# A two-layer trunk on one core: the order of conditioning groups, first norm, filters and gate projections

### What is the reference?

```python
for i in range(DEPTH):
    mod_x = jax.nn.silu(c) @ w_ada[i] + b_ada[i]          # 1024 -> 6 * 1024
    mod_c = jax.nn.silu(c_ctx) @ w_ada[i] + b_ada[i]
    sx, sc = split(mod_x, 6), split(mod_c, 6)             # shift, scale, gate; twice
    hx = rmsnorm(x, norm_mix[i]) * (1.0 + sx[1]) + sx[0]
    hc = rmsnorm(ctx, norm_mix[i]) * (1.0 + sc[1]) + sc[0]
    yc, yx = mixer(hc, hx, ...)                           # layer 0: retention || hyena
    x = x + sx[2] * yx                                    # (ctx likewise in layer 0)
    hx = rmsnorm(x, norm_ffn[i]) * (1.0 + sx[4]) + sx[3]
    x = x + sx[5] * moe(hx, ...)
# layer 0's mixer:
q, k, v, g, u = split(h @ w_in)
ret = head_norm(retention(q, k, v)) * silu(g)
hy = hyena(u, conv_w, conv_b, hyena_filters(...), skip)   # long convolutions by transforms
y = concatenate([ret, hy]) @ w_out
```

### What was edited?

Only groups 0 to 3 (shift and scale) run in the first stage; 4 and 5 (gate) and 6 to 11 run in Hyena, two at a time; 12 to 17 run in retention; 18 to 23 run inside the attention steps of layer 1. All four token tiles are normed into a buffer of their own, turned, and copied to `hT` plainly; scale and shift are then applied in `hT` in place, by ScalarE (chunks 0 to 2) and VectorE (chunks 3 to 7). The four last gate projections of retention move into its first head, and the broadcasts "0a" and "0b" between its value and gate projections. Filter constants are loaded in two parts, and the constants of the experts later.

```diff
-FILL_HYENA = ((1, 1), (1, 1))
-FILL_RET = ((1, 1), (1, 1), (1, 1), (1, 1))
+FIRST_GROUPS = 4
+FILL_HYENA = ((2, 2), (2, 2))
+FILL_RET = (((("g", 4), ("g", 5)), (("g", 6), ("g", 7))), ((("m", 1),), (("m", 1),)),
+            ((("m", 1),), (("m", 1),)), ((("m", 2),), ()))
+FILL_DA = {3: 1, 5: 1, 7: 1, 9: 1, 11: 1, 13: 1}
+BCAST_1B_AT = 15
...
-FIRST_MODS = (mod_steps(0, 6)[0:3], mod_steps(0, 6)[3:7], mod_steps(0, 6)[7:])
+def first_steps():
+
+    norm = lambda t: [("norm_0a", 2 * t), ("norm_0a", 2 * t + 1)]
+    steps = [("filter_a", 0), ("mod", 0)] + norm(0) + norm(1) + [("filter_b", 0), ("mod", 1), ("modt", 0)]
+    steps += norm(2) + norm(3) + [("mod", 2), ("modt", 1)]
+    steps += [("filter_c", k) for k in range(8)] + [("mod", 3), ("modt", 2), ("modt", 3), ("mod_consts", 0)]
+    return steps + [("filter_dft", k) for k in range(10)]
...
-    o += [("vg_proj", k) for k in range(4 * NT)]
+    for n in range(3 * NT):
+        o += [("vg_proj", n)] + vg_bcasts(n)
     for h in range(RET_HEADS):
         o += [("ret_s", 4 * h + k) for k in range(4)]
-        o += fill(FILL_RET[h][0])
+        o += ret_fill(FILL_RET[h][0])
         o += [("ret_o", NT * h + t) for t in range(NT)]
-        o += fill(FILL_RET[h][1])
+        o += ret_fill(FILL_RET[h][1])
         o += [("ret_turn", NT * h + t) for t in range(NT)]
-    o += bcast("0b")
...
-    o += mod_steps(18, 6)
     for step in DA_STEPS:
         o += norm("1a", step[1]) if step[0] == "norm" else [("da_" + step[0], step[1])]
-    o += bcast("1a") + bcast("1b")
+    o += bcast("1a")
     for n in range(2 * DA_HEADS + LAG):
         if n >= LAG:
             o.append(("da_at", n - LAG))
         if n < 2 * DA_HEADS:
             o += [("da_s", 2 * n), ("da_s", 2 * n + 1)]
+        o += fill(FILL_DA.get(n, 0))
+        o += bcast("1b") if n == BCAST_1B_AT else []
...
+        taps_loads = [(fw3, A["hy_w3"][0]), (window, K["window"]), (skiprow, A["hy_skip"][0:1]), (dftf, K["dft_fwd"])]
...
-        stream("ada_1b", mods[18:], lambda n: ("mod", 18 + n))
         stream("da", [columns(da_in, 512 * c) for c in (2, 3, 4, 5, 0, 1)],
                lambda n: (("da_qk", 6), ("da_qk", 7), ("da_v", 3), ("da_v", 7), ("da_qk", 10), ("da_qk", 11))[n])
+        stream("fill_da", mods[18:], lambda n: ("mod", 18 + n))
...
# TensorE
-            first_mods_and_filters()
-            norm("0a", 2)
-            norm("0a", 3)
-            filter_transforms()
-            pe.wait_ge(moe_in, 16 * len(moe_loads))
-            bcast("0a")
-            all_norm_read("0a")
+            first_products()
+            pe.wait_ge(tokens_mixed, 2)
             hyena()
             retention()
-            bcast("0b")
...
             layer_moe(0)
-            mod_work(mod_steps(18, 6))
             attention()
...
# VectorE
             V.memset(csilu, 0.0).then_inc(c_zero, 1)
-            norm_rows("0a", 0)
-            norm_rows("0a", 1)
             dve.wait_ge(filter_in, 16 * len(filter_loads))
             filter_arg("filter_a", 0)
+            for j in range(NT):
+                norm_variance("0a", j)
+            for j in range(NT):
+                dve.wait_ge(deviation, j + 1)
+                link(V.reciprocal(rstd[:, j:j + 1], rstd[:, j:j + 1]))
+                V.tensor_scalar(hrow_first[:, j, :], X[:, j, :], rstd[:, j:j + 1], None, ALU.mult).then_inc(rows, 1)
...
             ins.then_inc(filt_taps, 1)
-
-            diagonals("0a")
-
+            finish_mods("0a")
+            for k in range(2 * NT):
+                ring.wait_read(dve, "norm_0a", k)
+            for c in range(3, KC):
+                for s in range(2):
+                    cols = slice(s * SEQ, (s + 1) * SEQ)
+                    m = [mod[:, 0, v, c, s:s + 1] for v in range(2)]
+                    ins = V.tensor_scalar(hT[:, c, cols], hT[:, c, cols], m[1], m[0], ALU.mult, ALU.add)
+            ins.then_inc(tokens_mixed, 1)
...
+            for tag in ("0ag", "0b"):
+                finish_mods(tag)
+            diagonals("0a")
+            diagonals("0b")
             for h in range(RET_HEADS):
```

More of the change, by code:

```diff
@@ L128 @@
 MODS = [(tag, n) for tag in ("0a", "0b", "1a", "1b") for n in range(6)]
-FILL_HYENA = ((1, 1), (1, 1))
-FILL_RET = ((1, 1), (1, 1), (1, 1), (1, 1))
+FIRST_GROUPS = 4
[4 more added lines that the diff above has]
+BCAST_1B_AT = 15
 N_FILL_HYENA = sum(map(sum, FILL_HYENA))
-LAST_MODS = (5, 17, 23)
-assert 6 + N_FILL_HYENA + sum(map(sum, FILL_RET)) == 18
+LAST_MODS = (FIRST_GROUPS - 1, FIRST_GROUPS + N_FILL_HYENA - 1, 17, 23)
+assert FIRST_GROUPS + N_FILL_HYENA + sum(x[1] for head in FILL_RET for part in head for x in part if x[0] == "m") == 18
+MOD_PARTS = {"0a": 1, "0ag": 2, "0b": 3, "1a": 4, "1b": 5}
 def mod_steps(first, count):
@@ L146, in mod_steps, with vg_bcasts @@
     return steps
-FIRST_MODS = (mod_steps(0, 6)[0:3], mod_steps(0, 6)[3:7], mod_steps(0, 6)[7:])
+def first_steps():
[4 more added lines that the diff above has]
+    return steps + [("filter_dft", k) for k in range(10)]
+def vg_bcasts(n):
+    return ALL_BCASTS[:bcasts_before("0bg")][n:n + 1]
 def da_steps():
@@ L285, in bcast @@
         return [(f"bcast_{tag}", k) for k in range(len(bcast_uses(tag)))]
-    filled = [6]
+    filled = [FIRST_GROUPS]
     def fill(count):
@@ L291, in fill, with ret_fill @@
         return mod_steps(filled[0] - count, count)
+    def ret_fill(part):
+        return [x for what, n in part for x in ([("vg_proj", 2 * NT + n)] if what == "g" else fill(n))]
     def moe(tag, tiles):
@@ L307, in moe @@
         return r
[L309 to L315, removed]
+    o = first_steps()
     for m in range(12):
@@ L483, in build @@
         H = r.take(2, 5, HW)
+        hrow_first = Region(phase_at).take(NT, D)
         dftf = r.take(2, 6 * P)
@@ L784, in _ @@
             experts_over(0)
-            for name in ("ada_1b", "da", "out_1"):
+            for name in ("da", "fill_da", "out_1"):
                 load_dense(name)
@@ L820, in mod_work @@
                     if what == "mod":
-                        groups = ((0, "ada_0a"), (6, "fill_hyena"), (6 + N_FILL_HYENA, "fill_ret"), (18, "ada_1b"))
+                        groups = ((0, "ada_0a"), (FIRST_GROUPS, "fill_hyena"),
+                                  (FIRST_GROUPS + N_FILL_HYENA, "fill_ret"), (18, "fill_da"))
                         at, name = max(x for x in groups if x[0] <= g)
@@ L843, in fill, with bcast_one @@
                 mod_work(mod_steps(filled[0] - count, count))
+            def bcast_one(stage, k):
+                pe.wait_ge(diag_ready, ALL_BCASTS.index((stage, k)) + 1)
+                b, full = use(stage, k)
+                products(b, [(ones, diag[:, k % 2].rearrange("p a b -> p (a b)"))], full)
             def bcast(tag):
                 for k in range(len(bcast_uses(tag))):
-                    pe.wait_ge(diag_ready, bcasts_before(tag) + k + 1)
-                    b, full = use(f"bcast_{tag}", k)
-                    products(b, [(ones, diag[:, k % 2].rearrange("p a b -> p (a b)"))], full)
+                    bcast_one(f"bcast_{tag}", k)
             def norm(tag, j):
@@ L855, in norm @@
                     b, full = use(f"norm_{tag}", 2 * j + half)
[L856 removed]
+                    turns(b, [HROW[tag][:, j % HROW[tag].shape[1], (4 * half + i) * P:(4 * half + i + 1) * P] for i in range(4)], full)
             def all_norm_read(tag):
@@ L895, in filter_transforms, with first_products @@
[L895 to L898, removed]
+            def first_products():
+                for what, k in first_steps():
+                    if what in ("mod", "modt"):
+                        mod_work([(what, k)])
+                    elif what == "norm_0a":
+                        if k % 2 == 0:
+                            norm("0a", k // 2)
+                    elif what == "filter_a":
+                        pe.wait_ge(filter_in, 16 * len(filter_loads))
+                        filter_layer("filter_a", fw1, fz)
+                    elif what == "filter_b":
+                        pe.wait_ge(filt_sin, 1)
+                        filter_layer("filter_b", fw2, fh[:, 0, :])
+                    elif what == "filter_c":
+                        if k == 0:
+                            pe.wait_ge(filt_sin, 2)
+                            pe.wait_ge(taps_in, 16 * len(taps_loads))
+                        t, n = k // 4, k % 4
+                        b, full = use("filter_c", k)
+                        products(b, [(fh[:, 1, tile_cols(t)], fw3[:, n * HW:(n + 1) * HW])], full)
+                    elif what == "mod_consts":
+                        pe.wait_ge(mod_in, 16 * len(mod_loads))
+                        b, full = use("mod_consts", 0)
+                        turns(b, [mod_rows_in], full)
+                    elif what == "filter_dft":
+                        if k == 0:
+                            pe.wait_ge(filt_taps, 1)
+                        o, m = k // 5, k % 5
@@ L956, in retention, with vg_project, ret_fill @@
```

(100 more changed lines are left out.)

86 lines of the change are left out of this document (36 added, 50 removed).

### What does the profiler show before the change?

One profiled execution on the slowest core, in us unless ns is written; L12 is line 12 of the kernel. 1 busy time (PEld: TensorE's weight loads), 2 busy tenths in 40 slices (PEclk: granted clock), 3 DMA queues, 4 the chain that ended last, 5 costly groups with the idle time before them and its releaser, 6 DMA issues.

```text
span 2382.6 us, 20109 instructions
## 1 busy us (share of the span) xinstructions
PE 2052.8 (86%) x7249; PEld 964.5 (40%) x7249; DVE 658.4 (28%) x1730; ACT 422.6 (18%) x889; POOL 584.2 (25%) x605
## 2 busy tenths in 40 slices
PE   4798899888988999999999759986769999887881
PEld 1474444343453444444444214433444444332330
DVE  1423320143354222222221026235451111111104
ACT  1320001132111211111111111124211112111110
POOL 2000000000002445555454100000013545455441
PEclk9898999989989999999999879997879999999896
DMA  9123222242053999999999694310068999999994
GB/s 353 60 71 106 78 71 71 101 147 106 27 221 127 330 351 418 413 406 404 400 385 383 252 371 157 106 71 1 15 244 301 377 407 395 380 419 415 407 376 172
DMA packets 134678, 589.18 MB, mean 247 GB/s; under 512 B 23866, under 2 KB 24677, under 8 KB 81392
## 3 DMA queue, kind: packets, MB, share of 16 engines
q0 software_dynamic: 84224, 465.89, 49.2%
q1 hardware_dynamic: 46992, 118.57, 13.5%
q10 hardware_dynamic: 3360, 3.37, 0.5%
HBM read 580.41 MB, written 51.38 MB: 265 GB/s over the span
## 4 chain that ended last, share of the span: by engine, by line
PE 68%; DMA 19%; DVE 8%; issue 2%; ACT 2%; POOL 0%; SPq 0%; DVEq 0%; POOLq 0%; ACTq 0%
PE ps L802 49%; DMA arena<-in_exp_w_up,arena 13%; PE ps L1062 9%; DMA arena<-in_w_ada 4%; PE ps L1079 3%; PE ps L1164 3%; PE ps L809 2%; PE ps L828 1%; DMA arena<-y_rows 1%; DVE arena L2157 1%; DVE arena L2146 0%; ACT arena L1305 0%; DVE arena L2145 0%; ACT arena L1356 0%; PE ps L1145 0%
## 5 line engine op out<-in xcount | busy, mean ns | idle before, releaser
L802 PE MATMUL ps<-arena 128*128 128x512 f32 (+5 forms) x3282 | 1365.2, 579 | 67.5 <-DVE arena L1827 18.1
L802 PEld LDWEIGHTS ps<-arena 128*128 128x128 f32 (+2 forms) x3282 | 634.3, 209 | 691.8 <-issue 592.0
L1062 PE MATMUL ps<-arena 128*64 128x512 f32 x1216 | 292.6, 637 | 60.3 <-DMA arena<-in_exp_w_up,arena 60.3
L2064 DVE SCALAR_TENSOR_TENSOR arena<-ps,arena 128x256 f32<-128x256 f32 x90 | 60.4, 671 | 632.8 <-ACT arena L1503 632.8
L2240 POOL DMA_DIRECT2D h_rows<-arena x6 | 3.2, 537 | 904.7 <-DVE arena L1645 904.7
L2203 POOL DMA_INDIRECT arena<-in_exp_w_gate,arena x122 | 123.3, 1010 | 397.2 <-PE ps L1062 197.0
L1062 PEld LDWEIGHTS ps<-arena 128*64 128x64 f32 x1216 | 99.4, 146 | 228.0 <-issue 228.0
L1356 ACT ACTIVATE arena<-ps 128x512 f32<-128x512 f32 (+3 forms) x181 | 96.0, 545 | 458.7 <-PE ps L802 268.5
L809 PE MATMUL ps<-arena 128*128 128x128 f32 x535 | 97.6, 299 | 70.0 <-DVE arena L2146 31.1
L1503 ACT ACTIVATE arena<-ps 128x256 f32<-128x256 f32 x90 | 34.8, 386 | 660.3 <-PE ps L802 330.9
L828 PE MATMUL ps<-arena 128*32 128x512 f32 x384 | 96.0, 646 | 64.8 <-DMA arena<-in_w_ada 64.8
(11 more groups left out here) (208 smaller groups left out, 897.4 us busy)
## 6 DMA issues: line engine op xcount, KB each, us to landing
arena<-in_w_ada SPq DMA_DIRECT2D x24, 2048.0 KB, 10.3
arena<-y_rows POOLq DMA_DIRECT2D x24, 1024.0 KB, 6.9
arena<-in_ab_w_in SPq DMA_DIRECT2D x9, 2048.0 KB, 7.9
arena<-in_da_w_in SPq DMA_DIRECT2D x6, 2048.0 KB, 9.9
arena<-in_ab_w_out SPq DMA_DIRECT2D x3, 2048.0 KB, 7.7
arena<-in_exp_w_gate SPq DMA_DIRECT2D x6, 1024.0 KB, 19.4
arena<-in_exp_w_up SPq DMA_DIRECT2D x6, 1024.0 KB, 21.4
arena<-in_exp_w_down SPq DMA_DIRECT2D x6, 1024.0 KB, 23.4
```

The source lines that it names most:

```text
L802: mm = nc.tensor.matmul(dst, l, r, start=(i == 0), stop=(i == last))
L1062: mm = nc.tensor.matmul(dst[j * HALF_SLOTS:(j + 1) * HALF_SLOTS, :], x[:, c * P + j * HALF_SLOTS:c * P + (j + 1) * HALF_SLOTS], w[j][:, :, ...
L2064: V.scalar_tensor_tensor(out=act_chunks(act[:, i, :]), in0=pairs_of(ps[:, 2 + i, ED:2 * ED]), scalar=slot_w[:, v:v + 1], in1=pairs_of(gsil ...
```

### What were the times without the change?

| | |
|---|---|
| time, median of three runs | 2389.34 us (2378.59 to 2392.28) |
| profiled execution | 2384.48 us, span 2382.6 us, mean granted clock 0.937 |
| TensorE busy | 2052.8 us (86%), VectorE 658.4 us (28%), ScalarE 422.6 us (18%) |
| chain that ended last | TensorE 68%, DMA 19%, VectorE 8% |
| TensorE busy in 0 to 20 / 20 to 40 / 40 to 60 / 60 to 80 us | 0.00 / 13.43 / 15.81 / 9.82 us |
| DMA share in the same four | 0.93 / 1.05 / 1.05 / 0.46 |
| TensorE busy in 450 to 500 us | 39.07 us, granted clock 0.90 |

### What happened to the run time?

The kernel now needs 2.8% less time.

The kernel after takes 2316.43 us (2314.58 to 2321.24, four runs), the kernel before 2388.52 us beside it; the ratio is 0.9716, interval 0.9697 to 0.9736. It is 72 us faster. The profiled execution, the shortest of the four, took 2314.58 us, with a span of 2312.7 us (2382.6 before).

The account below looks back on a forecast made before the run. Three stretches that leave TensorE waiting were taken to set the gain: 33 + 20 + 16 = 69 us, of which 66 us were taken off 2389.34 us, giving 2323 us, range 2300 to 2350 us.

Parts of the forecast that it names:

- first stage: Start of the kernel: four conditioning groups ahead put the taps at 52 us, the projections at 72 us; 33 us saved.
- Hyena and retention: Two fills per Hyena gap, gate projections and earlier broadcasts in retention's first head; idle time and clock give 20 us.
- layer 1: Second layer: about 31 us saved at the first norm, 12 us and 3 us returned inside attention; net 16 us.
- the term of the clock: Hyena and retention: "a little clock" comes back beside idle time of some 18 us, say 20 us together.
- The strongest way to end slower: Late weights for doubled fills stretch eight gaps in Hyena and retention, six in attention, by over 6 us; 2400 us; slower 0.03.

### Why was the prediction right?

The forecast was 2323 us (2300 to 2350), as a sum of 33 us in the first stage, 20 us in Hyena and retention and 16 us in layer 1, cut to 66 us. Measured were 2316.43 us against 2388.52 us, 72 us less, and in the traces 29.6, 27.4 and 15.6 us, less 1.4 us in layer 0's experts and 1.4 us at the end. The main cause is that TensorE stands less in three places where it waited in the order of the program: for the filter taps in the first stage (29.6 us), in the gaps of Hyena and retention, whose filling also raised its clock (27.4 us), and in front of layer 1's norm, for conditioning groups whose weights were still to land (15.6 us net of what attention gave back).

**First stage: 33 us forecast, 29.6 us measured; the size nearly right, the step that does most of it not named.** The prediction put the taps of the filters at 52 us; the transforms behind them started at 56.06 us. It put the first projections at 72 us instead of 106 us, which is 34 us and not the 33 us of its sum. Counted back from the first turn of Hyena (119.69 and 90.11 us) by 32 records at 6.99 us for 16, they began at 105.7 us and now at 76.1 us.

Its reason was that four conditioning groups stand ahead of the taps instead of six, with 4 MB less to load. The kernel after has only three of them ahead of the filter products, and it is this place that matters most. With all six groups back in the first stage, in the new order, the first turn of Hyena came at 90.95 us, 0.8 us later, and the kernel took 2321.11 us. With the filter products alone then put back behind the sixth group, it came at 106.48 us and the kernel took 2335.71 us, 14.6 us more. VectorE needs some 8 us behind the last filter product to finish the taps. Placed early, most of this runs beside the last groups (TensorE stood 3.05 us for it in the kernel after); placed late, TensorE stands for it (8.14 us in that run, 11.41 us in the kernel before, where VectorE also had the norm's rows to do first). The prediction's reason is not shown to be wrong for the old order: with the filter products late, the fifth and the sixth group held TensorE for 11.8 us ahead of them, so two groups fewer could be worth up to that much there, an estimate; no run has four groups in that order.

The rest of the 29.6 us, 13.2 us, lies between that run (106.48 us) and before (119.69 us). Read from the traces and not run apart, it is 2.7 us by which the last filter product ends earlier (67.49 and 64.83 us), 6.6 us less from there to the transforms, as VectorE's row work is gone from between them, and 4.0 us less for the records behind, mainly because four broadcasts, eight records, left this place.

**Hyena and retention: 20 us forecast, 27.4 us measured; the places right, the term of the clock mis-sized.** The prediction said that two groups fit the gap of about 8 us that VectorE leaves in Hyena, that four gate projections fill the waits of retention's first head, and that idle time of some 18 us and "a little clock" come back, 20 us together.

In Hyena the waits for VectorE fell from 18.0 to 1.9 us, which the four added groups used up. On top the stretch became 7.7 us shorter, and that is the clock: across the first two gaps the granted clock was 0.87 before (199 to 250 us), a mix of the 1.2 and 2.4 GHz levels, and 1.00 after (168 to 222 us), so that one set of 32 records took 14.02 us instead of 16.99. It was shown without the change: the kernel before, with its four fills computed twice over, was 8.3 us faster (2377.56 against 2385.9 us beside it, ratio 0.9965, 0.9952 to 0.9977) for 14.5 us of useless work, 13.7 us of which took the place of waits. The Trainium skill has this in "TensorE: Matmul & The Clock Gate", section "Part 1: The HAM clock gate (the "warmup" mystery)": "the default state is throttled, and activity releases the throttle." The trace agrees, with 0.87 before the added work and 1.00 with it.

In retention the stretch took 313.7 us before and 293.9 us after, 19.8 us less. The waits fell by 9.6 us (29.6 to 20.0). The busy time fell by 10.1 us: two conditioning groups less, 8.6 us of records, and four broadcasts more, some 3.5 us by the rate of 6.99 us for 16 records, which leaves some 5 us for the clock (granted 0.96 and 0.98). Over both stages the clock is thus worth some 13 us, where the forecast of 20 us had left 2 us for it, and idle time, less the work that moved in from the first stage, some 14 us, where it had 18. So this part of the sum came out 7 us too low by this term. With the four gate projections alone put back ahead of the first head the kernel took 2325.8 us, 9.4 us more.

One profile is not the last word on the size. In four further profiles with the same instructions the stretch took between 296.4 and 300.4 us, so retention's gain lies between 13 and 20 us.

**Layer 1: right in size and in both signs, the wait named only in part.** The prediction gave about 31 us at the norm and 15 us back inside attention. Measured were 30.0 and 14.3 us; with these groups alone put back where they were, 28.4 and 14.5 us in the trace, and the kernel took 2337.79 us. The prediction blamed ScalarE, which had to empty six groups first. More exactly, TensorE and ScalarE both took the groups in order, and the groups waited for weights. In the run with them put back the first combined rows were ready at 1341.1 us. By then the products of only two groups had run; the third got its weights at 1346.1 us, four went through in the 22 us after, and ScalarE began the norm at 1368.4 us. TensorE waited 35.3 us for these weights in all, most of it before the rows were ready, when the norm could not have run either.

Inside attention, 12.8 us of the price are the products: cut to a quarter, they left the stretch at 95.5 us instead of 108.3, and the kernel at 2307.07 us. The prediction had 12 us for them and 3 us for the late broadcasts, for which about 3 us are left.

**The strongest way to end slower** was that weights for the doubled fills arrive late and every gap stretches by over 6 us. In the kernel after no fill in Hyena, retention or attention waited for its weights, and in attention the price was 2.1 us a group (12.8 us over six).

### What carries over to other kernels?

Issue early, ahead of work that waits for late transfers, whatever starts a long chain on another engine: here eight products moved ahead of the last conditioning groups were worth 14.6 us, and once they were early, two groups fewer in front moved the first turn by only 0.8 us. Filling TensorE's gaps pays twice, once for the work placed there and once for the clock of the products behind them. Work that waits for transfers belongs behind, not ahead of, work whose inputs are ready, even if a tighter stage then gives back half of the gain, as attention did here (14.3 of 30.0 us).

### What was not expected of the hardware?

Useless products in a gap made the kernel before faster: 14.5 us of repeated work in four gaps cost no time, and the granted clock beside them went from 0.87 to 1.00, for 8.3 us.

The same instructions behind the same wait can get another clock in another execution. The kernel after and the one with the quartered attention products are identical up to layer 1, and both reach the first turn of retention within 0.3 us of each other (268.24 and 268.55 us). The outputs of retention's second head, 24 records behind the same wait of 3.62 us, then took 5.42 us in the first, at a granted clock of 1.00, and 8.16 us in the second, at 0.66:

```profile
459.90 5.42 PE L817 MATMUL ps<-arena 128*128 128x256 f32 x24 [3.62 <-DVE arena L1916]
```

```profile
462.71 8.16 PE L817 MATMUL ps<-arena 128*128 128x256 f32 x24 [3.62 <-DVE arena L1917]
```

By the second norm the two are 6.8 us apart (562.16 and 568.99 us). What set the two apart was not found. A single pair of profiles can thus be off by some 6 us in a stretch where TensorE waits again and again, as it does in retention; there the medians of the timed executions are the safer measure.
